# A differential-attention stage with full-row score matmuls on zero-padded queries, projections issued in three pieces, and causal masks and normalisation on GpSimd

## What was changed

Query tiles get two planes, each with 64 rows of queries and 64 rows of zeros, and each score matmul uses all 128 rows of keys and of one plane. The zeros are written once, by VectorE; each query job is then evacuated by two half-height operations. A projection of 8 contraction pieces is issued as 3, 3 and 2 behind three successive steps, and jobs and transposes share one schedule. The causal mask and the final scaling by the reciprocal norm move from VectorE to GpSimd, both in GpSimd's own order of steps. The four sums of squares write to four separate places and no longer wait for each other. Rings shrink: 3 tiles of probabilities for 4, 4 of queries for 5. The gate tile uses memory that exists already. TensorE waits for the memsets behind its first 12 projections and no longer ahead of them.

```diff
@@ -894,14 +894,14 @@
             back(NT - 1)
 
 
-def diff_stage(nc, sbuf, sem, ps, psw, win_v, part, mask_bf, ident_bf, hT, ydT,
+def diff_stage(nc, sbuf, sem, ps, psw, win_v, cstt, part, mask_bf, ident_bf, hT, ydT,
                shared, d_w, c_w):
-    d_init, d_lam, d_lam_a = sem("d_init"), sem("d_lam"), sem("d_lam_a")
+    d_init, d_zero, d_lam, d_lam_a = sem("d_init"), sem("d_zero"), sem("d_lam"), sem("d_lam_a")
     d_rot, d_z = sem("d_rot"), sem("d_z")
     d_rfree = [sem("d_rfree%d" % i) for i in range(8)]
     d_qk, d_exp, d_mask, d_pv, d_oev = sem("d_qk"), sem("d_exp"), sem("d_mask"), sem("d_pv"), sem("d_oev")
-    d_c, d_od, d_ss, d_pow, d_on, d_y = (sem("d_" + n) for n in ("c", "od", "ss", "pow", "on", "y"))
-    LA, NP, NPRO, NQ = 2, 4, 12, 5
+    d_c, d_od, d_ss, d_rs, d_pow, d_on = (sem("d_" + n) for n in ("c", "od", "ss", "rs", "pow", "on"))
+    LA, NP, NPRO, NQ = 2, 3, 12, 4
     STEPS = [(h, g, kb) for h in range(NH) for g in range(8) for kb in range(4 * g + 4)]
     NS = len(STEPS)
     START = [i for i, (h, g, kb) in enumerate(STEPS) if kb == 0]
@@ -909,18 +909,34 @@
     NDIAG = [sum(kb >= 4 * g for h, g, kb in STEPS[:i]) for i in range(NS + 1)]
     JOBS = [(h, b, j) for h in range(NH) for b in range(NB) for j in range(4)]
 
-    JOB_AT = {(9 * (i - NPRO)) // 2: i for i in range(NPRO, len(JOBS))}
     TURN = LA + 7
-    TURN_AT = {e + TURN: n for n, e in enumerate(END)}
     LASTIT = NS + TURN + 2
-
+    SPLIT = ((0, 3), (3, 6), (6, 8))
+    PIECES, JOB_END, TURN_AT = {}, {}, {}
     uses = [("job", i, (7, 0, 1, 2, 3)[i % 5]) for i in range(NPRO)]
+    i, n, piece, rest = NPRO, 0, 0, 0
     for s in range(LASTIT):
-        if s in TURN_AT:
-            uses.append(("turn", TURN_AT[s], 7))
-        if s in JOB_AT:
-            uses.append(("job", JOB_AT[s], 7))
+        if piece > 0 or (rest == 0 and i < len(JOBS) and 2 * s >= 9 * (i - NPRO)
+                         and not (n < len(END) and s >= END[n] + TURN)):
+            PIECES[s] = (i, SPLIT[piece])
+            piece = (piece + 1) % len(SPLIT)
+            if piece == 0:
+                JOB_END[s] = i
+                uses.append(("job", i, 7))
+                i, rest = i + 1, 1
+        elif rest == 0 and n < len(END) and s >= END[n] + TURN:
+            TURN_AT[s] = n
+            uses.append(("turn", n, 7))
+            n += 1
+        else:
+            rest = 0
+    assert i == len(JOBS) and n == len(END)
+    for s, i in JOB_END.items():
+        h, b, j = JOBS[i]
+        assert j == 3 or s < START[8 * h + b]
     where = {(kind, i): (u, bank, sum(x[2] == bank for x in uses[:u])) for u, (kind, i, bank) in enumerate(uses)}
+
+    ends = {e: n for n, e in enumerate(END)}
 
     def done(kind, i):
         return where[kind, i][0] + 1
@@ -938,14 +954,14 @@
     with ExitStack() as es, nc.Block() as block:
         lamt = sbuf(es, "lamt", [128, 8], F32)
         j64 = sbuf(es, "j64", [128, 64], F32)
-        qdb = [sbuf(es, "qd%d" % i, [128, 512], BF16) for i in range(NQ)]
+        qdb = [sbuf(es, "qd%d" % i, [128, 2, 512], BF16) for i in range(NQ)]
         V1b = [sbuf(es, "V1_%d" % i, [128, 32, 129], BF16) for i in range(2)]
         ptb = [sbuf(es, "pt%d" % i, [128, 2, 512], BF16) for i in range(NP)]
         osb = sbuf(es, "osb", [128, 8, 129], F32)
         odb = sbuf(es, "odb", [128, 4, 128], F32)
         onb = [sbuf(es, "odn%d" % i, [128, 4, 128], BF16) for i in range(2)]
-        tz = sbuf(es, "tz", [128, 512], F32)
-        junk = j64[:].bitcast(BF16)
+        tz = cstt
+        junk = sbuf(es, "djunk", [128, 4, 128], BF16)
         smb = [sbuf(es, "dsm%d" % i, [128, 20], F32) for i in range(2)]
         mhalf = sbuf(es, "dmhalf", [128, 4], F32)
         dgs = sbuf(es, "dgs", [128, 4], F32)
@@ -992,15 +1008,36 @@
             pool.memset(mhalf[:], -0.5)
             pool.memset(V1b[0][:, :, 128], 1.0)
             pool.memset(V1b[1][:, :, 128], 1.0).then_inc(d_init, 1)
-            for n in range(32):
-                pool.wait_ge(d_ss, 5 * n + 5)
+            pool.wait_ge(d_init, 1)
+
+            def mask(s):
+                f = cut(s)
+                pool.wait_ge(d_exp, s + 1)
+                pool.tensor_tensor(out=ptb[s % NP][:, :, f:f + 128], in0=ptb[s % NP][:, :, f:f + 128],
+                                   in1=mask_bf[:].unsqueeze(1).to_broadcast([128, 2, 128]), op=ALU.mult).then_inc(d_mask, 1)
+
+            def normalise(n):
+                pool.wait_ge(d_rs, n + 1)
                 pool.tensor_tensor(out=rstd(n), in0=rstd(n), in1=mhalf[:], op=ALU.pow).then_inc(d_pow, 1)
-                if n in (6, 14):
-                    load(2 + n // 8)
-                if n == 23:
-                    load_cross(0)
-                if n == 30:
-                    load_cross(2)
+                pool.wait_ge(d_pow, n + 1)
+                if n >= 2:
+                    pool.wait_ge(d_rot, done("turn", n - 2))
+                for t in range(4):
+                    pool.tensor_scalar(out=onb[n % 2][:, t, :], in0=odb[:, t, :], scalar1=rstd(n)[:, t:t + 1], scalar2=None,
+                                       op0=ALU.mult).then_inc(d_on, 1)
+
+            for s in range(LASTIT):
+                if s < NS and STEPS[s][2] >= 4 * STEPS[s][1]:
+                    mask(s)
+                if s - LA - 3 in ends:
+                    n = ends[s - LA - 3]
+                    normalise(n)
+                    if n in (6, 14):
+                        load(2 + n // 8)
+                    if n == 23:
+                        load_cross(0)
+                    if n == 30:
+                        load_cross(2)
 
         @block.tensor
         def _(pe):
@@ -1012,22 +1049,23 @@
             def ready(kind, i):
                 pe.wait_ge(d_rfree[bank(kind, i)], nth(kind, i))
 
-            def project(i):
+            def project(i, cs=(0, 8)):
                 h, b, j = JOBS[i]
                 wd = diff_weights(shared, h % 2, j)
-                if b == 0:
+                if b == 0 and cs[0] == 0:
                     pe.wait_ge(d_w[h % 2][j], 16 * (h // 2 + 1))
-                o = take("job", i)
+                o = take("job", i) if cs[0] == 0 else ps[bank("job", i)]
                 if j != 2:
-                    for c in range(8):
+                    for c in range(cs[0], cs[1]):
                         m = pe.matmul(o[:], lhsT=wd[:, c, :], rhs=hT[:, c, b * 512:(b + 1) * 512], start=c == 0,
                                       stop=c == 7, skip_group_check=True)
                 else:
-                    for tt in range(4):
-                        for c in range(8):
-                            m = pe.matmul(o[:, tt * 128:(tt + 1) * 128], lhsT=hT[:, c, (4 * b + tt) * 128:(4 * b + tt + 1) * 128],
-                                          rhs=wd[:, c, :], start=c == 0, stop=c == 7, skip_group_check=True)
-                m.then_inc(d_rot, 1)
+                    for u in range(4 * cs[0], 4 * cs[1]):
+                        tt, c = u // 8, u % 8
+                        m = pe.matmul(o[:, tt * 128:(tt + 1) * 128], lhsT=hT[:, c, (4 * b + tt) * 128:(4 * b + tt + 1) * 128],
+                                      rhs=wd[:, c, :], start=c == 0, stop=c == 7, skip_group_check=True)
+                if cs[1] == 8:
+                    m.then_inc(d_rot, 1)
 
             def scores(s):
                 h, g, kb = STEPS[s]
@@ -1041,9 +1079,8 @@
                         ready("job", 32 * h + 4 * g + j)
                 f = cut(s)
                 for m in range(2):
-                    r = slice(64 * m, 64 * m + 64)
-                    x = pe.matmul(pair(s)[:, m, f:512], lhsT=keys(h, kb * 128, 128)[r, :],
-                                  rhs=qdb[(8 * h + g) % NQ][r, f:512], start=True, stop=True, skip_group_check=True)
+                    x = pe.matmul(pair(s)[:, m, f:512], lhsT=keys(h, kb * 128, 128),
+                                  rhs=qdb[(8 * h + g) % NQ][:, m, f:512], start=True, stop=True, skip_group_check=True)
                 x.then_inc(d_qk, 1)
 
             def values(s):
@@ -1071,9 +1108,10 @@
                     x = pe.transpose(out=o[:, t * 128:(t + 1) * 128], in_=onb[n % 2][:, t, :], identity=ident_bf[:])
                 x.then_inc(d_rot, 1)
 
-            pe.wait_ge(d_init, 1)
             for i in range(NPRO):
                 project(i)
+            pe.wait_ge(d_init, 1)
+            pe.wait_ge(d_zero, 1)
             for s in range(LASTIT):
                 if s < NS:
                     scores(s)
@@ -1081,8 +1119,8 @@
                     values(s - LA)
                 if s in TURN_AT:
                     turn(TURN_AT[s])
-                if s in JOB_AT:
-                    project(JOB_AT[s])
+                if s in PIECES:
+                    project(*PIECES[s])
 
         @block.scalar
         def _(act):
@@ -1105,8 +1143,8 @@
                 if s >= NP:
                     act.wait_ge(d_pv, s - NP + 1)
```

(50 more changed lines are left out.)

## The computation

```python
def diff_causal_attention(q, k, v, lam):        # q,k: (B,H,2,S,64); v: (B,H,S,128); S = 4096
    for j in range(S_ // Q_BLOCK):
        lo, hi = j * Q_BLOCK, (j + 1) * Q_BLOCK
        s = jnp.einsum('bhmqd,bhmkd->bhmqk', q[:, :, :, lo:hi], k[:, :, :, :hi]).astype(jnp.float32) * scale
        mask = jnp.arange(hi)[None, :] <= jnp.arange(lo, hi)[:, None]
        p = jax.nn.softmax(jnp.where(mask, s, -jnp.inf), axis=-1)
        pd = p[:, :, 0] - lam * p[:, :, 1]
        outs.append(jnp.einsum('bhqk,bhkd->bhqd', pd.astype(v.dtype), v[:, :, :hi]))
...
        od = rmsnorm(od, dnorm_g[l].reshape(Hd, DIFF_V_DIM)) * (1.0 - lam_init)
        y_d = od.reshape(B_, S_, DIFF_WIDTH) * jax.nn.silu(z_d)
```

## Baseline

| what | value |
| --- | --- |
| time, median of 3 runs | 1509.02 us (1505.15 to 1509.83) |
| profiled execution | 1505.27 us, span of the core shown 1503.7 us |
| spans of the 8 cores | 1492.9 to 1503.7 us, granted clock 0.976 to 0.979 |
| busy share of the span | PE 90%, PEld 52%, DVE 51%, ACT 62%, POOL 21% |
| busy in 480 to 540 us, inside the attention stage | PE 57.84, ACT 41.70, DVE 21.00, POOL 2.02 us of 60 |
| busy in 900 to 1000 us, inside it as well | PE 92.71, ACT 67.78, DVE 39.49, POOL 7.56 us of 100 |
| L1023, projections: idle of PE before it | 16.5 us in all, 6.5 of it for the memset of V's ones by GpSimd (L994) |
| L1217, mask on VectorE | x128, 289 ns each |
| L1195, normalisation on VectorE | 128x128, 306 ns each |

### Its profile

How to read it: one execution, slowest core, us unless ns; L and a number is a source line. 1 busy time by engine, 2 the same in 40 slices (tenths; PEclk the granted TensorE clock), 3 DMA queues, 4 the chain that set the end, 5 groups by cost and what they waited for, 6 DMA issues and landing times. The chain is left out here.

```text
span 1503.7 us, 34653 instructions; the slowest of 8 cores (1492.9 to 1503.7 us)
## 1 busy us (share of the span) xinstructions
PE 1355.2 (90%) x11307; PEld 778.3 (52%) x11464; DVE 766.3 (51%) x2190; ACT 925.7 (62%) x1583; POOL 315.4 (21%) x464
## 2 busy tenths in 40 slices
PE   3899799986799999899998999989997899999997
PEld 2555455554455565555555555645554444445543
DVE  3554488897363332633326333264332655666664
ACT  3553588876167777576775767757695544454452
POOL 6641288888000010000010000010002000000000
PEclk9999899998899999999999999999998999999999
DMA  9950000040000003000030000030004514333323
GB/s 208 237 172 24 1 2 2 9 43 9 1 2 2 2 2 30 1 2 2 2 30 2 2 2 2 2 29 2 2 2 51 105 57 126 121 119 125 127 85 112
DMA packets 72571, 69.66 MB, mean 46 GB/s; under 512 B 30288, under 2 KB 64208, under 8 KB 72400
## 3 DMA queue, kind: packets, MB, share of 16 engines
q1 hardware_dynamic: 39120, 52.34, 10.8%
q0 software_dynamic: 33280, 15.10, 8.8%
HBM read 65.75 MB, written 16.78 MB: 55 GB/s over the span
## 5 line engine op out<-in xcount | busy, mean ns | idle before, releaser
L1107 ACT ACTIVATE pt<-psw 128x1024 bf16<-128x1024 f32 (+1 forms) x576 | 510.3, 963 | 179.7 <-PE psw L1045 176.9
L1062 PE MATMUL psw<-V,pt 128*128 128x129 bf16 x4224 | 344.4, 223 | 11.8 <-DVE osb L1160 6.2
L1062 PEld LDWEIGHTS psw<-V,pt 128*128 128x128 bf16 x4224 | 242.7, 98 | 136.8 <-issue 131.6
L1045 PE MATMUL psw<-qd,shared 64*128 64x512 bf16 (+3 forms) x1152 | 215.1, 368 | 6.4 <-ACT pt L1107 2.6
L997 POOL TENSOR_TENSOR dsm<-dsm,dmhalf 128x4 f32<-128x4 f32 x32 | 32.3, 1011 | 725.7 <-DVE dsm L1187 725.7
L1023 PE MATMUL psw<-hT,shared 128*128 128x512 bf16 x688 | 167.1, 381 | 16.5 <-POOL V L994 6.5
L369 PE MATMUL psw<-hT,wm_bf 128*128 128x512 bf16 x489 | 119.7, 385 | 6.6 <-DMA wm_bf<-w_in 3.1
L1348 PE MATMUL psw<-hT,shared 128*128 128x512 bf16 x484 | 117.8, 386 | 4.2 <-PEq L938 1.7
L1023 PEld LDWEIGHTS psw<-hT,shared 128*128 128x128 bf16 x768 | 71.2, 98 | 82.9 <-issue 14.6
L1045 PEld LDWEIGHTS psw<-qd,shared 64*128 64x128 bf16 x1152 | 59.5, 92 | 97.8 <-issue 51.0
L1217 DVE TENSOR_TENSOR pt<-pt,mask_bf 128x256 bf16<-128x256 bf16 x128 | 37.0, 289 | 103.2 <-ACT pt L1107 102.5
(11 more groups left out here) (202 smaller groups left out, 2050.5 us busy)
## 6 DMA issues: line engine op xcount, KB each, us to landing
hT<-x SPq DMA_DIRECT2D x32, 512.0 KB, 5.9
out<-hT SPq DMA_DIRECT2D x32, 512.0 KB, 3.3
shared<-w_in POOLq DMA_DIRECT2D x24, 256.0 KB, 7.2
kT<-x SPq DMA_DIRECT2D x9, 512.0 KB, 6.5
zs<-x SPq DMA_DIRECT2D x8, 512.0 KB, 6.8
scr<-x SPq DMA_DIRECT2D x8, 512.0 KB, 7.2
vc<-x SPq DMA_DIRECT2D x7, 512.0 KB, 7.4
shared<-w_kv POOLq DMA_DIRECT2D x8, 256.0 KB, 8.7
```

Of the source, the lines that this page charges most:

```text
L1045: x = pe.matmul(pair(s)[:, m, f:512], lhsT=keys(h, kb * 128, 128)[r, :], rhs=qdb[(8 * h + g) % NQ][r, f:512], start=True, stop=True, skip_ ...
L1062: x = pe.matmul(ps[4 + a // 3][:, (a % 3) * 129:(a % 3 + 1) * 129], lhsT=ptb[s % NP][:, m, t * 128:(t + 1) * 128], rhs=V1b[h % 2][:, kb, : ...
L1107: act.activation(out=ptb[s % NP][:, :, f:512], in_=pair(s)[:, :, f:512], func=AF.Exp).then_inc(d_exp, 1)
```

## Timing with the edit

New time over old: 1.0199, so slower.

The changed kernel took 1537.98 us (median of 5 runs) against 1509.02 us; the ratio is 1.0199, with a 95% interval of 1.0177 to 1.0221. It is about 29 us slower. One of the five runs of each kernel fell in a slower state of the chip; the medians count it, the ratio does not. The profiled execution has a span of 1534.2 us, and the granted clock of its cores is 0.969 to 0.974, where it was 0.976 to 0.979.

What follows compares the result with a forecast made beforehand. TensorE was taken to bound the attention stage; -10 (full rows), -25 (pieces), -6.5 (first wait) and +20 (GpSimd) summed to about -21 us, giving 1488 us, range 1455 to 1530.

Steps and rivals of the forecast that it cites:

- full rows: Attention scores: full-row matmuls keep a full step at 0.89 us and save 0.06 to 0.16 on narrow diagonal ones, about 10 us.
- pieces: Projections in the attention stage: pieces of 0.65 us win back about 1 us a group of ScalarE's idle time, 25 us.
- the first wait: At the attention stage's first projection: TensorE's wait of 6.5 us goes.
- 20 for GpSimd: Masks on GpSimd in the attention stage: a loss of about 15 us and some 5, +20 in the sum.
- slow masks: Diagonal steps without a piece: a GpSimd mask near 0.65 us, VectorE's 0.29, exceeds the short score time; about 15 us lost.
- masks delayed by the normalisation: GpSimd in the attention stage: where normalisation delays masks, some 5 us are lost.
- The sum of 22.3 us of TensorE's work against 24 us a group: Attention groups: each takes 24 us while TensorE's own work sums to about 22.3, leaving room for the pieces' gain.
- The rival in the prediction: Attention stage: gaps stay and 0.21 us lands on most steps, or masks stall nearly every diagonal; about 1560 us, slower 0.20.

## Looking back

### Why the prediction was wrong

Forecast were 1488 us, 21 us faster; measured were 1537.98, 29 us slower and outside the range. In what follows a group is one head and 512 queries, in steps of 128 keys, the last four of which carry a causal mask.

**The main cause of the loss is the normalisation on GpSimd, in one queue with the masks.** A group's normalisation occupies GpSimd for 3.6 us (power 1.04, gap 0.23, four tiles 2.35). In the second group of each head it stands ahead of three masks whose exponentials are done, and TensorE waits 2.7 us in one piece (3.6 in the first head); in the fourth group the transposes wait for the scaled tiles, 1.8 to 2.1 us in three of the four heads. With the four scalings alone given back to VectorE, masks staying where they are, the kernel took 1505.17 us and not 1537.98, ratio 0.9969 to the kernel before. With only the masks and the scaling moved, and nothing else of the change, it took 1.0160 times the time of before.

**Two steps failed, and the larger one is the gains.** The sum was 10 us for full rows, 25 for pieces and 6.5 for the first wait, less 20 for GpSimd. With masks and scaling given back to VectorE the rest of the change was worth 0.41% (0.09% to 0.73%), about 6 us, where 41.5 had been set down for it. GpSimd cost 35 us where 20 had been set down. So of the 50 us between forecast and result 35 are gains that did not come and 15 are GpSimd's.

**GpSimd: 15 us were set for slow masks and 5 for masks delayed by the normalisation.** The price of a mask was right (0.65 us forecast, 0.67 measured), but masks alone, with the scaling on VectorE, cost about 2 us, within the noise: 1505.17 against 1503.07 us. The scaling alone cost 12 us (1515.36 against 1503.07), and both together 35 (1537.98 against 1503.07). The 15 us were too many and the 5 too few. The scaled tile was never priced: 604 ns each on GpSimd, 306 before. The transposes, which wait for it as well, were not in the sum: inside the attention stage TensorE waited 10.9 us for scaled tiles after the change, 10.2 with the masks given back to VectorE and none with the scaling given back. And the clock was left out.

The Trainium skill, "GPSIMD Engine Reference", section 4.1 Engine selection, puts two-input elementwise work on GpSimd at about twice VectorE's time and one-input work at roughly line rate. The masks come near the first (670 ns against 289, 2.3 times); the scaling, one tensor input of 128x128 in fp32, does not agree with the second here (604 ns against 306), and the measurement decides.

**The clock adds to the price.** From the first to the last exponential of the attention stage TensorE's granted clock was at 1.2 GHz, half of its other level, for 34.1 us after the change, 13.7 us before, and 6.8 us with the scaling given back to VectorE. After the change it came in eight stretches of 3.4 or 6.8 us. Six of them began during a wait of 2.1 to 3.6 us for a mask or a scaled tile or within 1 us of its end, the other two within 1 us of a wait of 1.3 us for VectorE. Not each wait was followed by one: a wait of 1.8 us for scaled tiles was not. In the second group of the third head the mean granted clock was 0.79 (0.88 before), in the fourth 0.93 (1.00 before). At half clock the twelve matmuls of a piece took 1.49 us where they take 0.83. The kernel with the scaling given back has 16.9 us less of waits in that part of the stage (30.5 against 47.4; those for GpSimd alone fell by 22.0, some others grew), and 27.3 us less at 1.2 GHz, worth at most half of that, 13.7 us. The sum, an estimate of 31 us, is near the 30.8 us by which this part differs. The Trainium skill, "TensorE: Matmul & The Clock Gate", section What's actually happening, says that the clock is throttled by default and that activity releases it; the six stretches at the waits for GpSimd agree with that.

**Full rows: right on a full step, wrong in the sum.** The prediction said that two full-row matmuls at 0.43 us replace a concurrent 64-row pair at 0.21 us with a gap on either side, 0.89 us a step in both. The trace shows 0.89. Ten us were to come from the narrow diagonal steps. With the masks and scaling on VectorE, the kernel took 0.9959 of before with full rows and 0.9959 with 64-row pairs: nothing came that the intervals (about 5 us) would show. What isn't shown is where the gain of the narrow steps went.

**Pieces: the 25 us were read from the wrong engine.** In the kernel before, ScalarE's idle time of 99.8 us between 480 and 1060 us was taken for loss. But TensorE bounds the stage, and in that window the profile lists 1.5 us of waits of TensorE for exponentials. The 6 us that the change brought without the two moves also came with 64-row scores in place of full rows; how they divide among pieces, separate squares, rings and the later wait for the memsets was not tested. The pieces do matter beside full rows: taking them away there cost 21 us (1524.48 against 1503.07). The two timelines point to the cause, without an experiment that isolates it: a full-row pair ends 0.2 us later, 0.59 us for 0.39, and behind a whole projection ScalarE and then TensorE wait for that. ScalarE has no room to make it up: worked out from the starts in the traces, its full-width exponentials follow each other every 0.90 us before and every 0.92 us with full rows, where a step of TensorE takes 0.89. On this reading the pieces pay back what full rows would otherwise cost. The sum of 22.3 us of TensorE's work against 24 us a group was an average as well: the longest groups hardly became shorter (152.1 us before, 151.8 us with pieces and full rows, for four groups of 32 steps).

**The 6.5 us at the stage's first projection: gone by name only.** Before, TensorE sat idle 6.55 us until the memset of V's ones ended; after, it sat idle 6.07 us until its own queue came through the entry of the stage. 0.5 us was gained. The wait that ended last hid another of nearly the same length, and such a wait is worth only the distance to the next.

**The rival in the prediction** (the gaps stay and full rows cost extra, or masks stall nearly every diagonal, about 1560 us) named the right engine in its second half but the wrong work: neither did masks stall every diagonal nor did the gaps stay. Its price was too high for masks as well: 0.38 us more on each of 128 diagonal steps is 49 us, which on top of the forecast's own gains gives no more than about 1520 us.

**A rival that no experiment isolates** is that GpSimd's work slows VectorE's. The trace shows it, but it is small: of VectorE's squares in the changed kernel, the seven that overlapped a mask on GpSimd took 0.49 us on average and the others 0.29, 1.4 us of VectorE's time in all.

### What to carry to other kernels

When work moves to an in-order engine that also feeds the critical engine, price its longest block and look at what can stand behind it in the queue, at the narrowest place of the loop, not on average: here 3.6 us of normalisation ahead of 0.67 us masks cost 35 us together, against 12 and 2 for either alone. Look for all that waits for the moved result: the transposes here, and VectorE itself, which waited 7.5 us for scaled tiles before it could overwrite their input. What a smoother schedule can win is not the idle time of the engine beside the bounding one: of 99.8 us pieces returned about 6 at most with 64-row scores. The bounding engine's own waits for it (1.5 us) are nearer, but waits below 0.15 us are missing from them, and the starts of its instructions have to be compared too.

### What the runs showed of the hardware

- Two 64-row matmuls of 512 columns side by side end together after 0.39 us, two full-row ones after 0.59; yet a full step lasts 0.89 us with either, since the 64-row pair has a gap of about 0.1 us on either side. The time of the kernel was the same with both (ratio 0.9959 each).
- Six of the eight stretches at half clock in the changed kernel's attention stage (3.4 or 6.8 us each) began at waits of TensorE of 2.1 to 3.6 us, two at waits of 1.3 us. Against the kernel with the scaling on VectorE, 16.9 us more of waiting and 27.3 us more at half clock came with 30.8 us more of time, so between these two kernels a microsecond of waiting cost nearly two (an estimate).
- GpSimd took 604 ns for a 128x128 scaling from fp32 to bf16 (VectorE: 306), 670 ns for a two-input 128x256 product in bf16 (VectorE: 289), and 1036 ns for a power of four columns.
- VectorE's scaling of a 128x128 tile from fp32 to bf16 took 0.28 us by itself and 0.58 us on average where it overlapped a mask on GpSimd (93 and 15 tiles, in the kernel with masks on GpSimd and scaling on VectorE).
